# First weight slab in four pieces, remainders moved forward, bias rows repeated from DRAM

### What is the reference?

```python
h = _rmsnorm(x, norm_attn)
hq, hf, hi, hg, dq, dk, dv, mq, gl = _split_in(h @ w_in)        # D_MODEL = 1024
qa, ka, lfa, va = _hgrn_inputs(hq, hf, hi, lb)                  # lb: softmax of two logit rows
...
logits = jnp.einsum('bhqmd,bhkmd->bhmqk', q, k).astype(jnp.float32) * DIFF_SCALE
logits = logits + _t5_bias(rel_bias, pos_q, pos_k)[None, :, None]
p = jax.nn.softmax(jnp.where(visible, logits, -jnp.inf), axis=-1)
w = p[:, :, 0] - lam * p[:, :, 1]
return jnp.einsum('bhqk,bhkv->bhqv', w.astype(v.dtype), v)
```

### Which lines change?

The first slab is loaded, rounded and subtracted in four pieces of 128 x 512, whose loads stand between those of the first x tiles. VectorE makes three of its remainders and POOL the last. ScalarE makes `h_hi` of a tile ahead of its square, so a reload of an x slot now also waits for the square. POOL makes the remainder of slab 1 ahead of the own-row sum, VectorE that of slab 2 ahead of the first query. The bias rows go to DRAM once (8 x 384), then a transfer from DRAM to DRAM repeats them 128 times; the constants are issued ahead of that transfer, `fold_rows` and `rows_after` first, and the logits of the lower bound after the x tiles.

```diff
--- before.py
+++ after.py
@@ -84,6 +84,8 @@
 
 
 def dve_share(n):
+    if n == 0:
+        return SLAB // 4 * 3
     return 0 if EARLY <= n < LATE else slab_width(n) // 2 // P * P
 
 
@@ -429,7 +431,10 @@
          "first_results_out", "query_ready", "query_blocks_ready", "own_h_normed", "own_h_hi_ready",
          "own_h_lo_ready"))
     x_in = [g.early_sem(f"x{k}_in") for k in range(KT)]
-    stored = {n: g.early_sem(f"{n}_to_scratch") for n in ("own_h_hi", "own_h_lo", "bias_rows", "lb_rows")}
+    stored = {n: g.early_sem(f"{n}_to_scratch") for n in ("own_h_hi", "own_h_lo", "bias_one", "bias_rows",
+                                                         "lb_rows")}
+    piece_in = [g.early_sem(f"first_slab_piece{q}_in") for q in range(3)]
+    piece_hi, piece_lo = (g.early_sem(f"first_slab_{n}_ready") for n in ("hi", "lo"))
     near_in = [g.early_sem(f"own_near{n}_in") for n in range(2)]
     const_in = {n: g.early_sem(f"{n}_in") for n in (
         "own_hidden", "own_hidden_end", "group_hidden", "group_hidden_end", "diff_lambda", "map_rows", "base_row",
@@ -438,6 +443,7 @@
 
     LAST = PAIRS - 1
 
+    PIECES = [slice(q * SLAB // 4, (q + 1) * SLAB // 4) for q in range(4)]
     FIRST_KEYS = [f"K{h}{c}" for h in range(2) for c in range(3)]
     MS = ((6, 0, 512), (7, 512, 512), (6, 1024, COLS - 1024))
     ROWS_AT = 64
@@ -479,31 +485,43 @@
         def _(sp):
             def load_x(k):
                 if k >= 4:
+                    sp.wait_ge(sq_r, k - 3)
                     sp.wait_ge(hi_r, k - 3)
                     sp.wait_ge(lo_r, k - 3)
                 sp.dma_start(xs[:, k % 4, :], g.x["x_t"][:, k, :]).then_inc(x_in[k], 16)
+
+            def load_piece(q):
+                sp.dma_start(g.stage[0][:, PIECES[q]], g.x["weights"][0, :, PIECES[q]])\
+                    .then_inc(piece_in[q] if q < 3 else g.w_dma[0], 16)
             sp.dma_start(gcol[:], g.x["norm_attn"]).then_inc(gcol_in, 16)
             load_x(0)
-            g.load_w(sp, 0)
+            load_piece(0)
             sp.dma_start(table[:], g.x["rel_bias"]).then_inc(table_in, 16)
             sp.dma_start(hot[:], g.x["bucket_hot"]).then_inc(hot_in, 16)
-            sp.dma_start(lbr[:], by_head(g.x["lb_rows"])).then_inc(lbr_in, 16)
             for k in (1, 2, 3):
                 load_x(k)
+                load_piece(k)
+            g.loaded = 1
+            for k in (4, 5):
+                load_x(k)
             g.load_w(sp, 1)
-            for k in (4, 5, 6, 7):
+            for k in (6, 7):
                 load_x(k)
+            sp.dma_start(lbr[:], by_head(g.x["lb_rows"])).then_inc(lbr_in, 16)
             g.load_w(sp, 2)
             sp.wait_ge(bias_out, 1)
-            sp.dma_start(g.s["bias_row"], brow_s[:].unsqueeze(1).to_broadcast([HEADS, P, NREL]))\
-                .then_inc(stored["bias_rows"], 16)
+            sp.dma_start(g.s["bias_one"], brow_s[:]).then_inc(stored["bias_one"], 16)
             sp.dma_start(g.ident[:], g.x["ident"]).then_inc(ident_in, 16)
-            for dst, name in ((ob[:], "own_hidden"), (oend[:], "own_hidden_end"), (gb[:], "group_hidden"),
-                              (gend[:], "group_hidden_end"), (mrow[:], "map_rows"), (brow[:], "base_row"),
-                              (after[:], "rows_after"), (fold[:], "fold_rows")):
+            for dst, name in ((fold[:], "fold_rows"), (after[:], "rows_after"), (ob[:], "own_hidden"),
+                              (oend[:], "own_hidden_end"), (gb[:], "group_hidden"), (gend[:], "group_hidden_end"),
+                              (mrow[:], "map_rows"), (brow[:], "base_row")):
                 sp.dma_start(dst, g.x[name]).then_inc(const_in[name], 16)
             sp.dma_start(flat(dl[:].rearrange("p a b n -> p (a b) n")), g.x["diff_lambda"].to_broadcast([P, 4 * DH]))\
                 .then_inc(const_in["diff_lambda"], 16)
+            sp.wait_ge(stored["bias_one"], 16)
+            sp.dma_start(g.s["bias_row"].rearrange("h p n -> p h n"),
+                         g.s["bias_one"].unsqueeze(0).to_broadcast([P, HEADS, NREL]))\
+                .then_inc(stored["bias_rows"], 16)
             sp.wait_ge(lb_r, 2)
             sp.dma_start(by_head(g.s["lb_rows"]), lbr[:]).then_inc(stored["lb_rows"], 16)
             g.load_w(sp, 4)
@@ -626,12 +644,22 @@
                 R.wait_freed(act, n)
                 act.dma_start(g.s["base_state"][:, 2 * p:2 * p + 2, :], base[:]).then_inc(base_out, 16)
 
+            def round_piece(q):
+                if q < 3:
+                    act.wait_ge(piece_in[q], 16)
+                else:
+                    act.wait_ge(g.w_dma[0], 16)
+                act.activation(g.high[0][:, PIECES[q]], g.stage[0][:, PIECES[q]], ACT.Copy)\
+                    .then_inc(piece_hi if q < 3 else g.w_hi, 1)
+
             def square_and_round(k):
                 act.wait_ge(x_in[k], 16)
+                act.activation(g.hhi[:, k, :], xs[:, k % 4, :], ACT.Copy, scale=gcol[:, k:k + 1]).then_inc(hi_r, 1)
+                if k in (0, 1, 3, 5):
+                    round_piece((k + 1) // 2)
                 if k >= 2:
                     act.wait_ge(acc_r, max(k - 2, 1))
                 act.activation(sq[:, k % 2, :], xs[:, k % 4, :], ACT.Square).then_inc(sq_r, 1)
-                act.activation(g.hhi[:, k, :], xs[:, k % 4, :], ACT.Copy, scale=gcol[:, k:k + 1]).then_inc(hi_r, 1)
 
             def first_sums(n, of, dst):
                 act.wait_ge(first_full, n)
@@ -640,12 +668,11 @@
             act.wait_ge(gcol_in, 16)
             for k in range(KT):
                 square_and_round(k)
-                if k == 0:
-                    g.round_w(act, 0)
                 if k == 1:
                     act.wait_ge(bias_full, 1)
                     act.activation(brow_s[:], g.psum[0:HEADS, 7, 0:NREL], ACT.Copy).then_inc(bias_out, 1)
                 if k == 5:
+                    g.rounded = 1
                     g.round_w(act, 1)
             act.wait_ge(made, 2)
             for n, (bank, a, w) in zip((MSA, MSB, MSC), MS):
@@ -719,6 +746,10 @@
             dve.memset(g.eps[:], EPS).then_inc(made, 1)
             dve.memset(qb[:], 0.0).then_inc(zeroed, 1)
             dve.memset(gnear[:], 0.0).then_inc(zeroed, 1)
+            def rest_piece(q):
+                dve.wait_ge(piece_hi, q + 1)
+                dve.tensor_tensor(g.low[0][:, PIECES[q]], g.stage[0][:, PIECES[q]], g.high[0][:, PIECES[q]].bitcast(F32),
+                                  ALU.subtract).then_inc(piece_lo if q < 2 else g.w_lo_dve, 1)
             dve.wait_ge(gcol_in, 16)
             for k in range(KT):
                 x = xs[:, k % 4, :]
@@ -726,13 +757,16 @@
                 dve.scalar_tensor_tensor(g.hlo[:, k, :], x, gcol[:, k:k + 1], g.hhi[:, k, :].bitcast(F32), ALU.mult,
                                          ALU.subtract).then_inc(lo_r, 1)
                 if k == 0:
-                    g.rest_w_dve(dve, 0)
+                    rest_piece(0)
                 else:
                     dve.wait_ge(sq_r, k + 1)
                     if k > 1:
                         dve.wait_ge(acc_r, k - 1)
                     dve.tensor_tensor(acc[:], acc[:] if k > 1 else sq[:, 0, :], sq[:, k % 2, :], ALU.add)\
                         .then_inc(acc_r, 1)
+                if k in (1, 3):
+                    rest_piece((k + 1) // 2)
+            g.rested_dve = 1
             dve.wait_ge(lbr_in, 16)
             dve.tensor_tensor(lbm[:], lbr[:, 0, :], lbr[:, 1, :], ALU.max).then_inc(lb_sub, 1)
             dve.wait_ge(lb_sub, 1)
@@ -774,9 +808,9 @@
                 else:
                     dve.wait_ge(first_full, (KEY4, KEY5)[i - 4])
                     scaled(kt[:, h, a:a + w], g.psum[:, i, 0:w], a, w).then_inc(first_out, 1)
+            g.rest_w_dve(dve, 2)
             dve.wait_ge(first_full, QUERY)
             query_of(0, g.psum[:, 7, :]).then_inc(q_r, 1)
-            g.rest_w_dve(dve, 2)
             dve.wait_ge(lb_exp, 1)
             done(dve.tensor_tensor(lbm[:], lbr[:, 0, :], lbr[:, 1, :], ALU.add))
             done(dve.reciprocal(lbm[:], lbm[:]))
@@ -999,7 +1033,7 @@
                     pool.wait_ge(gb_r, p + 1)
                     load_group_near(p + 1)
 
-            g.rest_w(pool, 0)
+            g.rest_w(pool, 1)
             own = slice(0, LOC)
             pool.wait_ge(lo_r, KT)
             pool.wait_ge(acc_r, KT - 1)
@@ -1087,8 +1121,14 @@
                 ins.then_inc(first_full, 2)
 
             def first_keys():
-                wh, wl = g.w_parts(pe, ("DK", 0))
+                wh, wl = (t[:].rearrange("p (k n) -> p k n", n=SW) for t in (g.high[0], g.low[0]))
                 for k in range(KT):
+                    if k < 4:
+                        pe.wait_ge(piece_lo, k // 2 + 1)
+                    elif k < 6:
+                        pe.wait_ge(g.w_lo_dve, 1)
+                    else:
+                        pe.wait_ge(g.w_lo, 1)
                     if k == KT - 1:
                         square_sums(0)
```

(2 more changed lines are left out.)

### Where does the old version spend its time?

How to read it: one execution, slowest core, us unless ns; L and a number is a source line. 1 busy time by engine, 2 the same in 40 slices (tenths; PEclk the granted TensorE clock), 3 DMA queues, 4 the chain that set the end, 5 groups by cost and what they waited for, 6 DMA issues and landing times. The chain is left out here.

```text
span 1087.2 us, 17887 instructions; the slowest of 8 cores (1079.6 to 1087.2 us)
## 1 busy us (share of the span) xinstructions
PE 976.0 (90%) x7526; PEld 932.3 (86%) x7526; DVE 583.2 (54%) x750; ACT 431.1 (40%) x559; POOL 458.0 (42%) x314
## 2 busy tenths in 40 slices
PE   4879999999899998999977779999999886988897
PEld 3879989899899998999967778998999886988886
DVE  4423413244232532224535888662379787799986
ACT  5511151212412133212436843441666455555554
POOL 1364224420324213212104757640397664566663
PEclk9869998999999999999998969995999898999999
DMA  7668122212220122201109714541677664666563
GB/s 217 125 160 176 50 82 71 61 55 84 78 71 31 55 84 78 93 1 50 40 12 307 265 42 191 169 146 58 212 253 265 201 231 160 198 229 231 175 212 107
DMA packets 31549, 144.74 MB, mean 133 GB/s; under 512 B 6072, under 2 KB 12216, under 8 KB 17646
## 3 DMA queue, kind: packets, MB, share of 16 engines
q1 hardware_dynamic: 25774, 130.53, 37.6%
q0 software_dynamic: 4032, 11.96, 3.7%
q10 hardware_dynamic: 1664, 1.11, 0.4%
HBM read 134.67 MB, written 8.91 MB: 132 GB/s over the span
## 5 line engine op out<-in xcount | busy, mean ns | idle before, releaser
L288 POOL TENSOR_TENSOR weight_lo<-weight_stage,weight_hi 128x1024 fp32r<-128x1024 f32 (+2 forms) x65 | 215.6, 3319 | 280.8 <-ACT weight_hi L282 280.8
L353 PE MATMUL banks<-weight_hi,h_hi 128*128 128x256 f32 x800 | 229.6, 287 | 6.9 <-DMA fold_rows<-in_fold_rows 6.9
L355 PE MATMUL banks<-weight_hi,h_lo 128*128 128x256 f32 x800 | 225.6, 282 | 0.0
L354 PE MATMUL banks<-weight_lo,h_hi 128*128 128x256 f32 x800 | 224.5, 281 | 0.0
L353 PEld LDWEIGHTS banks<-weight_hi,h_hi 128*128 128x128 f32 x800 | 151.3, 189 | 8.7 <-DMA rows_after<-in_rows_after 7.1
L354 PEld LDWEIGHTS banks<-weight_lo,h_hi 128*128 128x128 f32 x800 | 152.3, 190 | 0.1
L355 PEld LDWEIGHTS banks<-weight_hi,h_lo 128*128 128x128 f32 x800 | 151.4, 189 | 0.0
L282 ACT ACTIVATE weight_hi<-weight_stage 128x2048 fp32r<-128x2048 f32 (+1 forms) x65 | 119.8, 1844 | 20.6 <-DMA weight_stage<-in_weights 16.4
L288 DVE TENSOR_TENSOR weight_lo<-weight_stage,weight_hi 128x1024 fp32r<-128x1024 f32 (+1 forms) x47 | 83.9, 1786 | 21.1 <-ACT weight_hi L282 20.0
L335 PE MATMUL banks<-own_h_parts,weight_hi 128*128 128x292 f32 x266 | 78.1, 372 | 14.8 <-POOL weight_lo L288 7.2
L317 PE MATMUL banks<-h_hi,weight_hi 128*128 128x348 f32 (+2 forms) x208 | 70.3, 338 | 17.7 <-POOL weight_lo L288 13.5
(11 more groups left out here) (399 smaller groups left out, 2490.4 us busy)
## 6 DMA issues: line engine op xcount, KB each, us to landing
weight_stage<-in_weights SPq DMA_DIRECT2D x76, 1024.0 KB, 5.5
weight_stage_late<-in_weights SPq DMA_DIRECT2D x18, 1024.0 KB, 5.2
weight_stage<-in_weights SPq DMA_DIRECT2D x12, 704.0 KB, 4.3
x_stage<-in_x_t SPq DMA_DIRECT2D x8, 521.0 KB, 7.2
cached_k_t<-in_cache_k_t POOLq DMA_DIRECT2D x4, 1024.0 KB, 7.6
cached_v<-in_cache_v POOLq DMA_DIRECT2D x4, 1024.0 KB, 6.1
weight_stage_late<-in_weights SPq DMA_DIRECT2D x4, 704.0 KB, 4.7
scratch_bias_row<-bias_rows SPq DMA_DIRECT2D x1, 1536.0 KB
```

Of the source, the lines that this page charges most:

```text
L288: return eng.tensor_tensor(self.low[slot][:, part], self.stage[slot][:, part], self.high[high][:, part].bitcast(F32), ALU.subtract)
L353: pe.matmul(out, xh[:, k, rows], wh[:, k, :], start=(k == 0), stop=False)
L354: pe.matmul(out, xh[:, k, rows], wl[:, k, :], start=False, stop=False)
L355: ins = pe.matmul(out, xl[:, k, rows], wh[:, k, :], start=False, stop=(k == KT - 1))
```

### What were the times without the change?

| | us |
|---|---|
| time, median of 3 runs | 1094.86 |
| time of the profiled execution | 1088.94 |
| its span, slowest core (cores 1079.6 to 1087.2) | 1087.2 |
| TensorE busy (matmul) | 976.0 (90%) |
| TensorE busy, 0 to 17 us | 1.43 |
| TensorE busy, 17 to 42 us | 24.79 |
| TensorE busy, 42 to 60 us | 13.79 |
| TensorE busy, 60 to 80 us | 13.07 |
| TensorE busy, 80 to 110 us | 30.00 |
| VectorE, ScalarE, POOL busy | 583.2, 431.1, 458.0 |
| granted TensorE clock, mean of the core | 0.941 |

### What was predicted before the run?

TensorE was taken to bound the first 70 us. Gains of 4.0, 4.2, 5.9, 5.1 and 2.2 us sum to 21.4; less 3 returned and 0 to 2 in the keys, 18 us gained: 1077 us, range 1067 to 1090.

### Did it help?

Run time went down by 1.4%.

The changed kernel takes 1078.08 us (median of 4 runs, 1077.52 to 1084.41) where the kernel before takes 1093.73 us beside it. The ratio is 0.9864, 95% interval 0.9835 to 0.9894: 14.9 us of 1093.73, faster, and within 2%. The ratio is that of the fast runs, which leave out one of 1112.11 us before the change, and so differs a little from that of the two medians. The profiled execution took 1078.17 us; its cores span 1060.6 to 1076.4 us, on average 13.9 us less than before (1069.8 against 1083.7).

What follows compares the result with a forecast made beforehand.

Steps and rivals of the forecast that it cites:

- first product at 13.2 us, 4.0 us gained: Kernel start, TensorE waiting until 17.21 us for POOL's half of the first slab's remainder: a quarter slab gains 4.0 us.
- the second wait goes, 4.2 us: Ahead of the query products: TensorE's 4.21 us wait for the second slab's remainder, behind POOL's own-row sum, disappears.
- queries at full clock, 5.1 us: The 48 query products, at granted clock 0.50 behind the second wait, take 5.1 instead of 10.2 us at 1.00.
- the third wait shrinks to 1 us, 5.9 us: Ahead of the value products: the 6.9 us wait shrinks to about 1 us, POOL's half of the third remainder ending then.
- values at full clock, 2.2 us: Start of the value products: about 20 of them no longer run at half clock, 2.2 us gained.
- 0 to 2 us lost in the keys: First key products: squares made later and DMA contention may starve them a little, losing 0 to 2 us.
- 3 us returned at the store of the own rows: First exponential, waiting for the own rows' store: its chain moves forward less than the scores, so 3 us are taken off.
- The strongest rival: Opening DMA: repeat and small stores delay slabs three to five over 20 us; about 1100 us; no separate chance given.

### Why was the prediction right, and where its steps missed?

The forecast was 1077 us, 18 us less than before; measured were 1078.08 us and a gain of 14.9 us (interval 11.6 to 18.0). That the time is only 1.1 us off is in part luck, for with one more run the kernel before measured 1093.73 us and not the 1094.86 that the forecast started from. The gain, which is what was worked out, is 3.1 us short.

**The main cause.** The kernel is faster because TensorE reaches the value products at 49.4 instead of 65.8 us (means of the eight cores), and of the 16.4 us between them 14.0 reach ScalarE's end. Two paths met there: the constants that the values need, held up behind the 37 us repeat of the bias rows on the same queue, and TensorE's own work, held up by two waits (for the first slab's and the second slab's remainder) and by query products at half clock. The later one set the start. With the constants' part alone (order, and repeat from DRAM) the ratio to before was 0.9954 (5.0 us, values at 62.3 us). With the other parts alone it was 0.9974 (2.8 us, values at 63.2 us). Together they gave 0.9864 (14.9 us). That is more than the sum of the two, because each part alone only exposes the other path. For the same reason taking out one part cost much: 12.0 us for the constants, 9.3 us for the moved remainders, 5.1 us for the four pieces (this last not clear of noise), 26.4 us in all for a gain of 14.9. Within the constants' part it is the order that counts: with the constants ahead, but the bias rows still repeated from SBUF, the values started at 50.5 us.

**The step "first product at 13.2 us, 4.0 us gained"** (first slab in pieces) was right in size: 16.4 to 11.9 us, 4.5 on average. With the slab in one piece again the first product was back at 16.3 us.

**The step "the second wait goes, 4.2 us"** (the wait ahead of the queries, for the second slab's remainder) held: 3.9 us on average before, none after. It comes back (3.8 us) when POOL's and VectorE's remainders go back to their places.

**The step "queries at full clock, 5.1 us"**: on average 10.5 us became 6.2, so 4.3 us. On six cores the full clock is granted and the queries take 5.5 us, 5.1 forecast (21 products in 2 us at 1.00). On the other two the grant fell to 0.50 at 40.9 and 40.3 us, with no wait of TensorE over 0.6 us ahead, and the queries took 10.1 and 6.3 us; that is nearly all of the missing 0.8 us. The step took the wait for the whole cause of the half clock, which the traces do not bear out. In the three kernels that have the wait all 24 cores ran the queries at 0.50, but on 13 of them the grant had fallen before the wait began, at or right behind 18 row-sum products of 2 columns; in the five kernels without the wait it fell there on 15 of 40 cores. That six of eight kept the clock here is therefore luck in part: with the bias rows repeated from SBUF, which leaves TensorE's work up to the values as it is, only two of eight did. What decides it is not shown.

**The step "the third wait shrinks to 1 us, 5.9 us"** (the wait ahead of the values) was mis-sized. On average the wait was 5.9 us and is now 1.7, so 4.2 us. It ends with VectorE's half of the third slab's remainder, not with POOL's. The two halves run at the same time, and in the timeline of the changed kernel (core 5) VectorE's takes 2.83 us where it took 1.22 us in the kernel before (core 1, the last row), with POOL's half long done:

```profile
46.07 2.36 POOL L290 TENSOR_TENSOR weight_lo<-weight_stage,weight_hi 128x1024 fp32r<-128x1024 f32 x1 [1.98 <-ACT weight_hi L284]
...
46.69 2.83 DVE L290 TENSOR_TENSOR weight_lo<-weight_stage,weight_hi 128x1024 fp32r<-128x1024 f32 x1
```

```profile
60.94 1.22 DVE L288 TENSOR_TENSOR weight_lo<-weight_stage,weight_hi 128x1024 fp32r<-128x1024 f32 x1
```

POOL's ends at 48.43, VectorE's 1.1 us later, about its own time alone. The Trainium skill ("SBUF — State Buffer", Who interferes with whom) says that VectorE and GpSimd share a pair of SBUF ports under an exclusive lock; by that rule VectorE stands still until POOL, which began first, is done, and the trace agrees.

**The step "values at full clock, 2.2 us"** missed. From the first value product to the first scores went 27.6 us before and 27.0 after, so 0.5 us. On six of the eight cores a wait of 2.1 to 2.2 us is left ahead of the values, and on each of them the grant went to 0.50 for 3.4 us behind it (on the slowest core at 50 to 54 us); a seventh began its values at the half clock of its queries.

**The step "0 to 2 us lost in the keys"** held: the key products took 29.2 us before and 29.9 after.

**The step "3 us returned at the store of the own rows"** held in TensorE's trace. The first exponential waits until the own rows lie in DRAM, and their store lands 10.4 us earlier than before, not 17. The scores move forward by 17.0 us, the first transpose by 13.6. With the own rows laid where the exponential need not wait, the transposes came 2.6 us earlier. The kernel's time did not show it.

The terms so add to 17.0 us at the scores where 21.4 were forecast, and 3.4 of them are returned. The third wait (1.7 us less than forecast), the values' clock (1.7) and the queries (0.8) make up nearly all of the difference. The strongest rival, that the repeat and the stores crowd out the later slabs for 20 us, did not come about: the fourth and fifth slab landed at 59.7 and 66.2 us, before the change at 71.0 and 86.2 (means of the cores).

### What carries over to other kernels?

Ahead of one start there are often several paths side by side. List when each is ready, not only which wait the profile names last: a part of a change that shortens one of them is worth little alone and much together, and what undoing a part costs is not what it brings alone.

A standstill of TensorE has a second price in the products behind it. Count what they take at the half clock, but give back only where no wait at all is left, and look in the windows whether the grant fell behind the wait or before it: where it fell before, it can fall with the wait gone, too.

A tile laid over another one ties two stages together. When everything ahead moves forward, look for the transfer out of such a tile: it may not move with the rest.

### What did the runs show that I had not expected?

- A store of 584 KB landed 30.7 us after its issue at 61.6 us, and 18.8 us after its issue in the kernel that made it 12.8 us later. In the 45 us from 50 us on the core moved only 171 GB/s on average, in 4219 packets of which 3352 were under 2 KB.
- Behind a wait of 3.4 us the clock stayed at 0.50 through 48 products that ran without a gap for 10.5 us, though it had fallen before that wait. Waits of 2.1 to 2.2 us were followed by a fall to 0.50 for 3.4 us. And in the five kernels without a wait ahead of the queries the grant fell there on 15 of 40 cores, with TensorE busy, at or right behind 18 products of 2 columns.
- The kernel before, the changed one and six variants, with the same program behind the opening but for one moved wait, took 970.1 to 975.4 us from the first transpose to ScalarE's last instruction. Differences of 2 to 3 us made at the opening can't be seen in the time of one kernel beside that.
